# The third activation sum by ScalarE and a transfer within SBUF, and two first filter taps on ScalarE

## What was changed

`t3raw` is no longer a VectorE subtraction. ScalarE writes minus x1b12 into it, and GpSimd's queue issues a transfer from SBUF to SBUF that adds x1b22 to it. The third weight slot's low part gets a buffer of its own, because its old one lies on x1b22, and several waits are moved to fit. The first tap (with bias) of the filter of hidden group 0 is done by ScalarE out of PSUM, for both halves; VectorE keeps the two later taps. The semaphore of the second norm's rows is merged with another.

```diff
+        lo_first = at("lo_first", [P, 1024], WR + 40 * KB, F32R)
...
+        def lo_slot(n):
+            return lo_first if n == 2 else slot_lo[(n + 2) % 3]
...
         def conv_terms(eng, dst, src, pars, step, count):
-            eng.tensor_scalar(dst[:, :], src[:, :], pars[2], pars[3], ALU.mult, ALU.add).then_inc(step, 1)
             for lag in (1, 2):
-                eng.wait_ge(step, count + lag)
+                if count + lag > 0:
+                    eng.wait_ge(step, count + lag)
                 last = eng.scalar_tensor_tensor(dst[:, lag:SEQ], src[:, 0:SEQ - lag], pars[2 - lag],
...
+            pool.wait_ge(t_hi, 1)
+            pool.wait_ge(x1_full_act, sum(full_on_act(a) for a in range(2 * KD)))
+            pool.wait_ge(x1_full_dve, sum(not full_on_act(a) for a in range(2 * KD)))
+            pool.dma_start(t3raw[:, :, :], x1b22[:, :, :], accum_op=ALU.add).then_inc(t_in, 16)
             for m in range(1, GROUPS + 1):
                 up_s3(m)
...
                 if k == 2:
-                    act.wait_ge(t_raw, 4)
-                    act.wait_ge(x1_lo_pool, KD)
+                    act.wait_ge(t_in, 16)
+                    act.wait_ge(t_raw, 3)
...
+            def t3_negated():
+                act.wait_ge(x1_lo_pool, KD)
+                act.activation(t3raw[:, :, :], x1b12[:, :, :], ACT.Copy, scale=-1.0).then_inc(t_hi, 1)
...
+            t3_negated()
             t_split(0)
             t_split(1)
             up_split(1)
...
+                if n in (3, 4):
+                    t, c = n - 3, 4 * (n - 3)
+                    act.wait_ge(t_lo, 1)
+                    for r in range(2, NS):
+                        act.wait_ge(zn_out[r], 16)
+                    act.activation(yy[:, t, :], ps[:, t, :], ACT.Identity, bias=fc[:, c + 3:c + 4],
+                                   scale=fc[:, c + 2:c + 3]).then_inc(tap, 1)
...
             def up_lo_part(n):
                 if n == 2:
-                    dve.wait_ge(t_raw, 3)
+                    dve.wait_ge(g0_done, 2)
+                if n == 5:
+                    dve.wait_ge(t_in, 16)
                     dve.wait_ge(x1_lo_pool, KD + KD // 2)
                     dve.wait_ge(x1_lo_dve, KD // 2)
...
             def up_s2(m):
+                if m == 2:
+                    dve.wait_ge(up_done, 3)
...
-                if k == 2:
-                    dve.wait_ge(x1_lo_pool, KD)
-                    dve.tensor_tensor(t3raw[:, :, :], x1b22[:, :, :], x1b12[:, :, :], ALU.subtract).then_inc(t_raw, 1)
                 if k == 3:
-                    dve.wait_ge(t_raw, 3)
+                    dve.wait_ge(t_hi, 1)
+                    dve.wait_ge(t_raw, 2)
...
             up_lo_part(1)
-            t_raw_part(2)
             t_lo_part(1)
```

More of the change, by code:

```diff
@@ L242, in build @@
         res_in = [sem(f"res_in{i}") for i in range(2)]
-        ln2_in = sem("ln2_in")
+        t_in = sem("t_in")
         x_hi, x_lo = sem("x_hi"), sem("x_lo")
@@ L573, in _ @@
             for r in range(2):
-                sp.dma_start(ln_rows[:, r, :], ln2_rows[r].partition_broadcast(P)).then_inc(ln2_in, 16)
+                sp.dma_start(ln_rows[:, r, :], ln2_rows[r].partition_broadcast(P)).then_inc(res_gb_in, 16)
             sp.wait_ge(out_bias, 16 * BIAS_BY_DMA)
@@ L1003, in silu @@
                 else:
-                    act.wait_ge(ff_step, 6)
+                    act.wait_ge(ff_step, 4)
                     act.activation(yy[:, 1, :], yy[:, 1, :], ACT.Silu).then_inc(silu_done, 1)
@@ L1465, in up_lo_part @@
                 dve.wait_ge(up_hi, n + 1)
-                dve.tensor_tensor(slot_lo[(n + 2) % 3][:, :], unit[m % 2][:, BLOCK[ORDER[i]], :],
+                dve.tensor_tensor(lo_slot(n)[:, :], unit[m % 2][:, BLOCK[ORDER[i]], :],
                                   slot_hi[(n + 2) % 3][:, :].bitcast(F32), ALU.subtract).then_inc(up_lo, 1)
@@ L1471, in t_lo_part @@
                 s, src = ((3, t1raw), (2, t2raw), (4, t3raw), (6, t4raw))[k]
-                dve.wait_ge(t_hi, k + 1)
+                dve.wait_ge(t_hi, (2, 3, 4, 5)[k])
                 if ORDER[s] in NEGATED:
@@ L1493, in later_taps @@
                 c = (2 * m + t) * 4
-                dve.wait_ge(tap, 2 * g + t + 1)
+                dve.wait_ge(tap, 2 * m + t + 1)
                 for lag in (1, 2):
@@ L1551, in conv_first @@
                 pars = [fc[:, 4 * t + r:4 * t + r + 1] for r in range(4)]
-                conv_terms(dve, yy[:, t, :], ps[:, t, :], pars, ff_step, 3 * t).then_inc(ff_step, 1)
+                dve.wait_ge(tap, t + 1)
+                conv_terms(dve, yy[:, t, :], ps[:, t, :], pars, ff_step, 2 * t - 1).then_inc(ff_step, 1)
             def residual_gain(r):
@@ L1682, in finish @@
                 dve.wait_ge(rstd_step, 3 + f)
-                dve.wait_ge(ln2_in, 32)
+                dve.wait_ge(res_gb_in, 64 + 32)
                 for i, (a, b) in enumerate(TAIL_PARTS):
@@ L2031, in up_product @@
                 fresh = what in ("P1", "P2", "P5")
-                hi, lo = slot_hi[(n + 2) % 3], slot_lo[(n + 2) % 3]
+                hi, lo = slot_hi[(n + 2) % 3], lo_slot(n)
                 for j in range(8):
```

## The program it belongs to

```python
x = layer_norm(alpha * x + mix, ln1_g[l], ln1_b[l])
ff = conv_ffn(x, w_up[l], w_ffn_conv[l], b_ffn_conv[l], w_down[l])
x = layer_norm(alpha * x + ff, ln2_g[l], ln2_b[l])
...
def conv_ffn(x, w_up, w_ffn_conv, b_ffn_conv, w_down):
    hid = jnp.einsum('bsd,df->bsf', x, w_up)
    hid = causal_dwconv(hid, w_ffn_conv, b_ffn_conv)
    val, gate = hid[..., :D_FF], hid[..., D_FF:]
    return jnp.einsum('bsf,fd->bsd', jax.nn.silu(gate) * val, w_down)
```

## Where the time went without the edit

| | us |
|---|---|
| median of 3 runs (2210.39 to 2217.24) | 2210.44 |
| profiled execution, its time | 2212.33 |
| profiled execution, its span | 2210.5 |
| TensorE matmuls busy (97%) | 2151.6 |
| VectorE busy (69%) | 1532.4 |
| ScalarE busy (43%) | 946.4 |
| GpSimd busy (10%) | 227.1 |

### Its profile

How to read it: one execution, slowest core, us unless ns; L and a number is a source line. 1 busy time by engine, 2 the same in 40 slices (tenths; PEclk the granted TensorE clock), 3 DMA queues, 4 the chain that set the end, 5 groups by cost and what they waited for, 6 DMA issues and landing times. The chain is left out here.

```text
span 2210.5 us, 31179 instructions
## 1 busy us (share of the span) xinstructions
PE 2151.6 (97%) x12991; PEld 1925.7 (87%) x12991; DVE 1532.4 (69%) x1605; ACT 946.4 (43%) x1104; POOL 227.1 (10%) x197
## 2 busy tenths in 40 slices
PE   9999999999999998999999999999999999999995
PEld 7888888888887878899999999999999978888874
DVE  3354324423329997777777777777777689999998
ACT  4332222221124445445555555545555465444442
POOL 0000000000001212000000000000000023221220
PEclk9999999999999999999999999999999999999998
DMA  6222222242228425667666766766665879775463
GB/s 235 95 96 78 94 95 77 90 158 97 100 108 228 153 81 168 185 184 194 187 172 176 212 175 167 196 184 168 174 180 160 256 216 237 221 231 135 147 195 76
DMA packets 86537, 352.56 MB, mean 159 GB/s; under 512 B 8204, under 2 KB 19500, under 8 KB 73088
## 3 DMA queue, kind: packets, MB, share of 16 engines
q1 hardware_dynamic: 63328, 263.22, 34.1%
q0 software_dynamic: 23072, 87.39, 20.0%
HBM read 326.46 MB, written 26.21 MB: 160 GB/s over the span
## 5 line engine op out<-in xcount | busy, mean ns | idle before, releaser
L1748 PE MATMUL ps<-xb,slot_hi 128*128 128x256 f32 x2408 | 687.1, 285 | 17.0 <-DVE hid L1488 9.8
L1749 PE MATMUL ps<-xb,slot_hi 128*128 128x256 f32 x2408 | 683.2, 284 | 0.0
L1750 PE MATMUL ps<-xb,slot_lo 128*128 128x256 f32 x2408 | 682.9, 284 | 0.0
L1748 PEld LDWEIGHTS ps<-xb,slot_hi 128*128 128x128 f32 x2408 | 463.6, 193 | 24.1 <-DVE slot_lo L1466 15.6
L1749 PEld LDWEIGHTS ps<-xb,slot_hi 128*128 128x128 f32 x2408 | 464.0, 193 | 0.0
L1750 PEld LDWEIGHTS ps<-xb,slot_lo 128*128 128x128 f32 x2408 | 463.8, 193 | 0.0
L751 ACT ACTIVATE w_hi<-raw 128x2048 fp32r<-128x2048 f32 x56 | 107.3, 1917 | 424.5 <-PE ps L1750 422.1
L1121 DVE TENSOR_TENSOR w_lo<-raw,w_hi 128x2048 fp32r<-128x2048 f32 x55 | 125.8, 2288 | 213.6 <-ACT w_hi L751 213.6
L1466 DVE TENSOR_TENSOR slot_lo<-unit_odd,slot_hi 128x1024 fp32r<-128x1024 f32 x154 | 188.8, 1226 | 98.7 <-ACT slot_hi L953 98.3
L1466 DVE TENSOR_TENSOR slot_lo<-unit_even,slot_hi 128x1024 fp32r<-128x1024 f32 x147 | 179.9, 1224 | 109.9 <-ACT slot_hi L953 109.8
L1748 PE MATMUL ps<-act_hi,w_hi 128*128 128x512 f32 x640 | 249.7, 390 | 0.0
(11 more groups left out here) (233 smaller groups left out, 3569.2 us busy)
## 6 DMA issues: line engine op xcount, KB each, us to landing
raw<-w_mix SPq DMA_DIRECT2D x56, 1024.0 KB, 4.7
unit_odd<-w_up SPq DMA_DIRECT2D x88, 512.0 KB, 5.6
unit_even<-w_up SPq DMA_DIRECT2D x84, 512.0 KB, 6.2
da<-w_down SPq DMA_DIRECT2D x16, 2048.0 KB, 12.9
unit_odd<-w_up POOLq DMA_DIRECT2D x44, 512.0 KB, 10.0
unit_even<-w_up POOLq DMA_DIRECT2D x42, 512.0 KB, 10.1
da<-w_down POOLq DMA_DIRECT2D x20, 1024.0 KB, 9.3
oa<-w_out SPq DMA_DIRECT2D x6, 2048.0 KB, 8.1
```

The costliest lines, as they stand in the source:

```text
L1748: pe.matmul(dst, a[0], b[0], start=first, stop=False, skip_group_check=onto)
L1749: pe.matmul(dst, a[0], b[1], start=False, stop=False, skip_group_check=onto)
L1750: return pe.matmul(dst, a[1], b[0], start=False, stop=last, skip_group_check=onto)
```

## Forecast, written ahead of the run

The prediction took TensorE as the limit outside 850 to 890 us, and inside set the fifth product's 1.9 us gain against the new transfer's delay: 0 to 2 us gained, about 1, giving 2209.4 us, range 2206.5 to 2213.0.

## Timing with the edit

Run time stayed within half a per cent, down by 0.22%.

Over 20 runs of each kernel the changed one takes 2208.82 us (2204.69 to 2214.99) and the kernel before 2213.49 us (2209.7 to 2221.13). The ratio is 0.9978, with a 95% interval of 0.9968 to 0.9987. That is 4.9 us gained, 2.9 to 7.1. (All gains here are worked out from the ratio and its interval; the plain difference of two medians can be up to 2 us off it.) The time lies in the predicted range, but partly because the median of before over 20 runs is 3 us above that of its first three, from which the forecast was counted; the gain is several times the predicted 1 us. The profiled execution of the changed kernel took 2207.9 us, its span is 2206.1 us.

A forecast was written before the change was run, and what follows sets the result against it.

The forecast's parts named there:

- removing the sum lets the third product start about 2.0 us earlier: First unit, wait for the third weight slot's low part: without VectorE's 2.29 us sum, the third product starts about 2.0 us earlier.
- this keeps some clock: At the third product: starting about 2.0 us earlier should keep some of the clock that a stall costs; no size given.
- ScalarE's negation fits in its idle time: Before ScalarE's first split: the negation, 1.92 us at its copy rate, fits in 3.29 us of idle time.
- the fifth product could come 1.9 us earlier: First unit: the fifth product comes 1.9 us earlier if the accumulating transfer for its weight slot lands when it did.
- the new transfer would push that weight transfer by about 2 us: Same queue, from about 854 us: 5.3 us of all engines, some 3 alone; the other 2 eat the 1.9 us gain.
- the two taps lie off the path: The two taps that ScalarE takes over were claimed to lie off the path; no gain was counted for them.
- from about 890 us on TensorE is the limit: The change was to act only from about 850 to 890 us; before and after that passage TensorE is the limit.

## Looking back

### Why the prediction was right in its direction and wrong in its size

The prediction expected 0 to 2 us gained, about 1; it was 4.9 us. That the time of 2208.82 us still lies in its range of 2206.5 to 2213.0 is in part luck: the range was counted from the 2210.44 us of three runs of the kernel before, whose median over 20 is 2213.49, and from there 4.9 us less would have fallen below it.

The main cause of the measured gain is VectorE's time ahead of two waits of TensorE. Taking only the third sum (2.29 us) off VectorE gained 2.9 us (0.7 to 5.1); taking only the two first taps off (0.81 and 0.80 us) gained 2.4 us (0.2 to 4.9); both gained 4.9 us (2.9 to 7.1), and 6.0 (3.3 to 8.6) when timed again. With idle work of about that length (2.48, 0.81 and 0.81 us) put on VectorE in the same places, and all else of the change left in, the kernel was back at the time of before (ratio 0.9996, 0.9984 to 1.0008). Marks within the traces, in us from the start of the first activation sum, are sharper than the times. The first two are VectorE's: the start of the low part of the third activation sum, and of the low part of the weight slot of the sixth product in the second unit (the `S4` slot). The third is TensorE's: its first matmul behind its waits for that slot and for the sum after it, near 910 us.

| kernel | third sum's low part | `S4` slot of the second unit | TensorE behind its waits |
|---|---|---|---|
| before | 21.82 | 51.71 | 58.11 |
| sum moved alone | 19.96 | 49.83 | 56.24 |
| taps moved alone | 21.83 | 50.43 | 56.83 |
| changed | 19.97 | 48.58 | 54.99 |
| changed, again | 19.96 | 48.55 | 54.95 |
| changed, idle work on VectorE | 22.37 | 51.99 | 58.39 |
| changed, transfer made twice | 27.07 | 55.65 | 62.05 |

The two parts add: 1.88 and 1.28 us at the second mark, 3.13 to 3.16 together. TensorE moves with VectorE, by the same amounts to 0.01 us.

Point by point:

- That removing the sum lets the third product start about 2.0 us earlier: right. From the first sum it started at 14.35 us before (866.24) and 12.15 after (864.81), and its wait fell from 2.4 to 0.2 us. That this keeps some clock was right too: from 865 to 870 us the granted clock was 0.70 before, half speed in part of the stretch, and 1.00 after. But little of this went further: TensorE then stood 3.7 us instead of 2.4 before the fifth product, which waits for VectorE's low part, and that came 1.85 us earlier.
- That ScalarE's negation fits in its idle time: right, 1.91 us in a gap of 3.29.
- That the fifth product could come 1.9 us earlier if the accumulating weight transfer lands when it did: right, 1.85 us, with the slot at 16.96 and 17.02 us.
- That the new transfer would push that weight transfer by about 2 us and eat the gain: wrong, and one of the two steps that failed. Its size was right (5.5 us of all engines beside a predicted 5.3), its collision was not. It moved its data from 855 to 861 us, where the engines had been all but idle before 858; the weight transfer, issued at 858.19 us, had moved no packet by 862 in the kernel before. The prediction had it under way 3 us behind 854. What was delayed were plain loads of the next unit (their median time to landing rose from 7.4 to 10.0 us). GpSimd waited for them longer before its own next transfer (4.9 us instead of 2.1), but TensorE had no wait from it. A collision would have cost: with the transfer made twice, the second one after the landing of the first, the weights were issued 5.2 us later and took 1.9 us longer to land behind it (12.6 instead of 10.7 us), the weight slot moved by 7.2 us, TensorE's wait there from 3.7 to 10.8 us, and the kernel by 10.0 us.
- That the two taps lie off the path: wrong, the other failed step. It rested on the premise that from about 890 us on TensorE is the limit, and the prediction had looked for TensorE's waits only to 900 us. Up to 904.9 us TensorE waited 2.2 us, for a weight slot that VectorE makes in its fixed order some 15 us behind the taps; moving the taps alone made that wait 0.9 us, and the slot and TensorE behind it came 1.28 us earlier. (TensorE's waits for the sum behind it grew from 2.1 to 2.9 us meanwhile, so a shorter wait alone would not have told what was gained; the marks do.)

What stays open: the marks account for 3.1 us by about 910 us, the two timings say 4.9 and 6.0. Their intervals begin at 2.9 and 3.3 us, so little or nothing more may be there, but a further gain of 1 to 3 us is as possible. The traces can't tell, since single executions wander behind 910 us by as much. VectorE's low part of the last weight slot of the projection, about 1745 us, starts at 895.95 us from the first sum before, at 890.46 and 892.37 in two executions of the changed kernel (5.5 and 3.6 us earlier), and at 894.73 with the idle work, 1.2 us earlier although that kernel had been 0.3 us behind at 910. A wait of TensorE's near 1770 us, 5.3 us before, was 5.4 and 3.6 us in the two executions.

The granted clock wanders too. Behind the same wait of 2.0 us, which ended at 907.65 us, one execution of the changed kernel had a granted clock of 0.79 from 910 to 915 us, and the other 1.00. The Trainium skill, in "TensorE: Matmul & The Clock Gate", section "What's actually happening", has only two levels, 1.2 and 2.4 GHz; by that, 0.79 is a stretch of both, and the trace agrees: matmuls of 256 columns started 0.21 us apart from 908.7 to 911.9 us and 0.12 us apart before and after. What it cost did not last: VectorE's low part of a weight slot at about 913 us stood at 60.99 us from the first sum in that execution and at 59.45 in the other, 1.5 us apart, and a later one, at about 928 us, at 75.11 and 74.97.

### What to carry to other kernels

Where an engine works through a fixed order and its queue carries a lag, work taken off it counts at every later wait until the lag has drained: look for the pauses of the bounding engine well behind the place of the change, here some 15 us on, before calling it off the path. A transfer is placed by when its packets move, not by its issue: ask the trace for the DMA queues' packets in the stretch, for the new transfer and for the one it may push. Count marks from a common event and sum the parts' marks; at a few us in 2,200 they decide what the times only suggest. Take them near the change: here they repeated to 0.04 us at 910 us, and only to 1.9 us at 1745.

### What was unexpected of the hardware

- Two accumulating transfers of one queue began very differently behind their issues. The one within SBUF, issued at 853.78 us, moved its first packets at 855.2 and had moved 0.66 MB by 858. The one of weights, issued at 858.19 us, moved nothing until after 862, in the kernel before, where its queue was empty; with the loads of the other queue running, it landed 10.6 us after its issue (10.7 in the changed kernel). In the Trainium skill, "DMA: Bandwidth & Descriptors", section "Specifications", a first-byte latency of about 1 us is stated for transfers issued by GpSimd; the one within SBUF, with 1.4 us, comes near it, the one of weights took about four times that. Why wasn't tried. With loads running, the second transfer within SBUF of the kernel that has two began 2.5 us after its issue.
- The transfer within SBUF moved its 1.05 MB in about 5.5 us of all engines, 190 GB/s, close to the mean rate of its queue over the kernel (198 GB/s), and took 9.6 us from issue to landing both alone and, in the run with two, behind running loads.
